# Gated layers, down product: the order of the four convolution taps and the additions to X on VectorE

### What does this kernel compute?

```python
def conv_ffn(h, buf, w_up, dw, dwb, w_down):
    u = h @ w_up
    full = jnp.concatenate([buf.astype(u.dtype), u], axis=1)
    gt, val = jnp.split(causal_dwconv(full, dw) + dwb, 2, axis=-1)
    return (jax.nn.silu(gt) * val) @ w_down, full[:, -(FFN_CONV_W - 1):]
...
        xp = xp + fp
        xs = xs + fs
```

### What was edited?

`taps` is cut into its two taps (`tap`) and the work on the sample columns and the stored columns (`samples`). In `down`, the four taps of a chunk stand one by one between the first four additions to X. `up` and the first chunk still call `taps`, whose order is the same as before.

```diff
-                def taps(q, v):
-
-                    row, s = rows[slot_of(q)][v], q // 2
-                    a, at, p = pcol + 8 * q + 4 * v, 10 * q + 4 * v, 20 * (q % 2) + 10 * v
-                    dve.wait_ge(*of_layer(l, "f_act", 4 * q + v + 1))
-                    for n in range(2):
-                        if n:
-                            dve.wait_ge(*of_layer(l, "f_conv", at + 1))
-                        stt(row[:, 0:T], ub[:, v, n:n + T], prm[:, a + n:a + n + 1], row[:, 0:T], ALU.mult, ALU.add,
-                            ss("f_conv"))
+                def tap(q, v, n):
+
+                    row, a = rows[slot_of(q)][v], pcol + 8 * q + 4 * v + n
+                    if n:
+                        dve.wait_ge(*of_layer(l, "f_conv", 10 * q + 4 * v + 1))
+                    else:
+                        dve.wait_ge(*of_layer(l, "f_act", 4 * q + v + 1))
+                    stt(row[:, 0:T], ub[:, v, n:n + T], prm[:, a:a + 1], row[:, 0:T], ALU.mult, ALU.add, ss("f_conv"))
+
+                def samples(q, v):
+
+                    row, s, p = rows[slot_of(q)][v], q // 2, 20 * (q % 2) + 10 * v
                     if q == 0 and v == 0:
                         dve.wait_ge(*of_layer(l, "f_sc", 3))
                     tt_(row[:, T:N], row[:, T:N], ff["sc"][:, 2 * q + v, :], ALU.add, ss("f_conv"))
                     if s >= 2:
                         dve.wait_ge(*of_layer(l, "f_st", 16 * (s - 1)))
                     copy(ff["ftl"][:, s % 2, p:p + 10], ub[:, v, T:T + 10], ss("f_conv"))
+
+                def taps(q, v):
+
+                    tap(q, v, 0)
+                    tap(q, v, 1)
+                    samples(q, v)
...
                 def down(i, c):
 
-                    taps(c, 0)
+                    tap(c, 0, 0)
                     xadd(i, 0)
+                    tap(c, 0, 1)
+                    samples(c, 0)
                     xadd(i, 1)
-                    taps(c, 1)
+                    tap(c, 1, 0)
                     xadd(i, 2)
+                    tap(c, 1, 1)
+                    samples(c, 1)
                     xadd(i, 3)
                     gated(c)
                     xadd(i, 4)
```

### What does the profiler show before the change?

The page is one execution under the profiler, slowest core; times in us unless marked ns, Lnnn a source line. Parts: engine busy times, 40 slices in busy tenths (PEclk is TensorE's granted clock), DMA queues, the critical chain, the costliest instruction groups (busy, mean ns, idle before and its releaser), DMA issues.

```text
span 3289.7 us, 50997 instructions
## 1 busy us (share of the span) xinstructions
PE 3109.3 (95%) x21134; PEld 2874.3 (87%) x21134; DVE 2201.8 (67%) x3177; ACT 1057.3 (32%) x1605; POOL 908.5 (28%) x544
## 2 busy tenths in 40 slices
PE   7999998799999899999999999799999899999997
PEld 7888887699579899999998877599679899999997
DVE  5655776552446877767777999751445967776778
ACT  4765222310122433333334222420132433323333
POOL 2111221132013344444442000123003344434442
PEclk9999998899999999999999999899999999999999
DMA  3111445323601011111112100011701111111112
GB/s 137 39 58 46 142 149 177 120 73 120 243 15 57 29 52 56 49 40 52 57 45 61 33 33 20 33 71 69 302 7 54 39 45 47 62 43 45 48 53 78
DMA packets 106297, 238.55 MB, mean 73 GB/s; under 512 B 20906, under 2 KB 28714, under 8 KB 104242
## 3 DMA queue, kind: packets, MB, share of 16 engines
q1 hardware_dynamic: 96082, 222.19, 19.9%
q10 hardware_dynamic: 9984, 13.09, 1.2%
HBM read 218.65 MB, written 17.32 MB: 72 GB/s over the span
## 4 chain that ended last, share of the span: by engine, by line
PE 74%; DVE 20%; issue 3%; ACT 2%; DMA 1%; POOL 0%; SPq 0%; DVEq 0%; PEldq 0%; ACTq 0%; PEld 0%
PE ps L662 28%; PE ps L1100 13%; PE ps L1178 11%; PE ps L1105 7%; DVE ub L1808 3%; DVE row L1812 3%; DVE ca L1812 3%; PE ps L1057 2%; PE ps L978 2%; PE ps L966 2%; PE ps L1034 2%; PE ps L795 1%; PE ps L765 1%; DVE X L1808 1%; PE ps L1260 1%
## 5 line engine op out<-in xcount | busy, mean ns | idle before, releaser
L612 POOL TENSOR_TENSOR Wh<-wraw,Wh 128x512 fp32r<-128x512 f32 x240 | 380.0, 1587 | 556.2 <-ACT Wh L1308 556.2
L599 POOL CAST Wh<-wraw 128x1024 fp32r<-128x1024 f32 x86 | 93.5, 1087 | 1535.8 <-PE ps L662 1160.7
L1808 DVE TENSOR_TENSOR X<-ps,X 128x1032 f32<-128x1032 f32 (+1 forms) x216 | 246.6, 1149 | 268.6 <-PE ps L662 157.9
L662 PE MATMUL ps<-Hh,Wh 128*128 128x344 f32 x1632 | 369.0, 335 | 41.3 <-DVE Hl L1808 16.8
L662 PE MATMUL ps<-Hl,Wh 128*128 128x344 f32 x1632 | 352.4, 325 | 0.0
L662 PE MATMUL ps<-Hh,Wl 128*128 128x344 f32 x1632 | 349.2, 323 | 0.0
L662 PEld LDWEIGHTS ps<-Hh,Wh 128*128 128x128 f32 x1632 | 278.6, 191 | 68.4 <-issue 33.2
L1178 PE MATMUL ps<-rowr,Wl 128*128 128x258 f32 x1824 | 272.0, 284 | 29.1 <-DVE X L1808 29.1
L1178 PE MATMUL ps<-rowr,Wh 128*128 128x258 f32 x2016 | 291.1, 283 | 3.3 <-DVE X L1808 3.3
L1308 ACT ACTIVATE Wh<-wraw 128x512 fp32r<-128x512 f32 (+1 forms) x254 | 164.7, 649 | 384.0 <-PE ps L1178 144.9
L662 PEld LDWEIGHTS ps<-Hl,Wh 128*128 128x128 f32 x1632 | 281.0, 192 | 0.0
(11 more groups left out here) (311 smaller groups left out, 6217.4 us busy)
## 6 DMA issues: line engine op xcount, KB each, us to landing
wraw<-in_wts SPq DMA_DIRECT2D x248, 256.0 KB, 3.1
wraw<-in_wts SPq DMA_DIRECT2D x100, 512.0 KB, 3.5
cc<-in_cmk SPq DMA_DIRECT2D x16, 1024.0 KB, 10.2
cc<-in_cmv SPq DMA_DIRECT2D x16, 1024.0 KB, 10.6
pg<-in_ck SPq DMA_DIRECT2D x48, 256.0 KB, 2.8
pg<-in_cv SPq DMA_DIRECT2D x48, 256.0 KB, 2.8
mwa<-in_memw SPq DMA_DIRECT2D x16, 512.0 KB, 8.3
mwb<-in_memw SPq DMA_DIRECT2D x16, 512.0 KB, 8.4
```

What stands on the lines that cost most here:

```text
L599: pool.tensor_copy(Wh[:, j, :], wraw[:, j, :]).then_inc(w_hi, 1)
L612: pool.tensor_tensor(blk[:, HW:2 * HW], units[u], blk[:, 0:HW].bitcast(F32), ALU.subtract).then_inc(ss("b_lo"), 1)
L662: ins = mm(o, w[:, wcol[0], wcol[1]:wcol[1] + P], r, start=first and a == 0, stop=last and a == 2)
L1808: ins = dve.tensor_tensor(out, a, b, op)
```

### What were the times without the change?

| | before |
|---|---|
| time, median of three | 3291.0 us |
| profiled execution: its own time / its span | 3291.53 / 3289.7 us |
| TensorE (PE) matmuls busy | 3109.3 us, 95% |
| weight loads (PEld) busy | 2874.3 us, 87% |
| VectorE (DVE) busy | 2201.8 us, 67% |
| ScalarE (ACT) / GpSimd (POOL) busy | 1057.3 us, 32% / 908.5 us, 28% |
| chain that ended last: PE / DVE | 74% / 20% |
| granted TensorE clock, 1100 to 1800 us | 1.00 |

### Did it help?

Run time went down by 1.2%.

The changed kernel takes 3254.4 us (median of four, 3251.6 to 3255.5). Its ratio to the kernel before is 0.9882, 95% interval 0.9871 to 0.9894: faster by 1.2%, about 39 us of 3291 (37 us by the medians).

The account below looks back on a forecast made before the run. TensorE was taken to bound the gated layers, with VectorE holding it up once in each down product. Removing 20 waits of 1.6 us gave 3291 - 20 x 1.6 = 3259 us, range 3253 to 3273.

Parts of the forecast that it names:

- 20 places worth 1.6 us each: Layers 0 and 1, ten down products each: TensorE's wait before its third output chunk, 1.6 us each, about 32 us in all.
- The whole wait goes, and does not return at the next addition: Down products: first addition ends at 1383.3, before TensorE asks (about 1384.0); second ends at 1386.8, wanted at 1386.9.
- Additions to X are not stretched by GpSimd: VectorE's additions in down products: never over 1.235 us before, not expected to lengthen with GpSimd working beside them.
- What TensorE gains is kept: Gated layers: TensorE's gain should be kept, since its other waits there are few; no separate size given.
- The feared slower side: Down products: taps and additions stretch to 2.2 us, four additions late, wait about 4.9 us, 3357 us; chance of slower 0.03.

### Why the prediction had the cause right and the size of a wait too small

The prediction forecast 3259 us and a range from 3253 to 3273. By the ratio the kernel takes 0.9882 x 3291 = 3252 us, by its own median 3254.4: at or just below the lower end of the range.

The main cause is what was forecast. Before, VectorE ran both gate taps and the sample columns ahead of the first addition to X, and TensorE stood still at its third output chunk until that addition was done. Now the addition comes after one tap and is done before TensorE asks. TensorE's waits on X in the down products fell from 34.0 to 1.7 us. With the gate row's taps split alone, the kernel took 3251.6 us, all of the gain; with the value row's taps split alone it took 3291.0 us, none of it.

**"20 places worth 1.6 us each": the number of places was right, the size was the step that failed.** The two layers' down-product stretches became shorter by 37.5 us, 1.88 us for each of the 20 products, and 3291 - 20 x 1.88 = 3253. The prediction took the listed wait as the loss. The list counts from the end of the last matmul's record, and in a running stream one matmul starts 0.12 us after another although each record is about 0.28 us long: 0.16 us of every pause lie under the last record. The first matmul after the pause took 0.388 us instead of 0.283, and the next one started 0.22 us behind it instead of 0.12: another 0.10. So 1.64 us listed are about 1.9 us lost, and the product with this pause became 1.90 us shorter, from 24.86 to 22.96 us. That the list falls short was measured a second time, with GpSimd's work moved away from the second tap: 0.70 us were listed for each product and 0.95 us lost. The split into 0.16 and 0.10 is read from the records, not isolated by a run. The Trainium skill bears on it in "Perfetto Trace Analysis", section "Summary: the profiler window per engine type": the end that the profiler gives for a TensorE instruction is an estimate. The records here show that each overlaps the next by more than half; whether their ends are right, no run here shows.

**"The whole wait goes, and does not return at the next addition": right, with more room than was reckoned.** The prediction allowed a second tap of 2.20 us and had the second addition end 0.1 us before TensorE's demand. The gate row's second tap took 1.27 us. In the old order it had run into GpSimd's subtraction; in the new order the first addition runs beside that subtraction and the tap comes later. The prediction carried the 2.20 us on as its worst case and did not see that GpSimd caused them. With GpSimd's work moved instead and VectorE's old order kept, the second tap took 1.28 us, the listed wait 0.73 us, and the kernel 3275.4 us. So of the 1.64 us, about 0.9 came from GpSimd and the rest from the order alone; the new order removes both.

**"Additions to X are not stretched by GpSimd": right.** Their longest record is 1.235 us in both traces.

**"What TensorE gains is kept": right.** No other row in the list of TensorE's waits grew by more than 1.5 us.

**The feared slower side, taps and additions all stretched and 4.9 us of wait per product,** did not come: no addition was stretched, and the four taps took 1.27 or 1.28 us in all 20 products.

### What carries over to other kernels?

Where a helping engine runs in a fixed order, put the operation that frees a buffer first among those whose inputs are ready, and move only what stands ahead of it; here one exchange brought all of the gain. When a listed wait of a pipelined engine is turned into time, take the period from start to start in an undisturbed stretch as the base, not the idle time alone. When an instruction takes longer in one place than its twins elsewhere, look at what its neighbour does at that moment: the extra time may be a wait that no list of waits shows.

### What did the runs show of the hardware?

A VectorE tap reads two tensors in on-chip memory outside PSUM. One that started while GpSimd's subtraction was running took 2.20 us (the gate row's second tap before the change) or 1.81 us (the value row's first tap, with GpSimd's work moved); one that was already running when the subtraction started took 1.27 us. The subtraction, for its part, took 2.17 us where it started during a tap, and 1.30 us where it started during an addition. An addition, which reads one operand from PSUM, took 1.22 us beside the same subtraction. So between tap and subtraction the one that started second was lengthened, and an addition was not. The Trainium skill, "SBUF — State Buffer", section "Who interferes with whom", says that a VectorE instruction with two SBUF inputs contends with a GpSimd instruction that reads SBUF, and that one with at most one SBUF input, outside VectorE's two-port modes, does not, and calls it a lock that one of the two holds for its whole instruction. The traces here agree with the first two statements; that the second one waits first and then runs at full speed is not shown, since its record is one piece.

A pause of TensorE of 1.64 us left the granted clock at 1.00. Pauses of 2.8 us, with one more tap put ahead of the first addition, went with a clock of 0.50, 1.2 GHz, for about 3 us or more in 19 of 20 products. The fall came between 0.7 us before the restart and 1.5 us after it, and made the matmuls behind the pause 1.3 to 2.7 us slower, 30 us in all; in the one product in which the clock stayed at 1.00 they were no slower. So one more tap ahead of the first addition cost 51 us in 20 products, and not the 23 us by which the listed pauses alone grew.
